# Three matmul passes reordered at the start of a product, and the last gates of a mixer in another order

## The diff under test

In the first half of `od_in`, `od_out`, `in20`, `in21`, `out20` and `out21` (`wide_half` with `first`), tiles 0-11 now go through all three passes, then tiles 12-15. Before, `out2` did tiles 0-11 of the first two passes, then 12-15 of the high pass, the whole low-weight pass and the last four tiles of the low-input pass; the other four products did one pass after the other over all 16 tiles. The operations are the same in number and size.

In the mixers of the second block the tanh of slot 25 comes ahead of the high parts and the weight split of `out2` on ScalarE; on VectorE the gate of slot 25, the low parts of tiles 8-11 and the low split of the first half's weights come ahead of the sums of slot 26, where before they came behind slots 26 and 27.

```diff
--- before.py
+++ after.py
@@ -769,7 +769,7 @@
 
                 pe.wait_ge(bank_free[u % R3], i * 4 + (2 * (u // R3) + 2))
                 pe.wait_ge(S["w_hi"], at(HALF0[name] + half + 1, k, i, 2))
-                early = 12 if name[:4] == "out2" else DT
+                early = 12
 
                 def from_high(first_, last):
                     for kk in range(first_, last):
@@ -786,21 +786,26 @@
                                    skip_group_check=True)
                     return last_
 
+                def from_low_weights(first_, last):
+                    for kk in range(first_, last):
+                        last_ = mm(main, WLO[half][:, kk, :], rhi[:, kk, :], start=False, stop=kk == DT - 1,
+                                   skip_group_check=True)
+                    return last_
+
                 if first:
                     from_high(0, early)
                     from_low(0, early)
-                    if early < DT:
-                        from_high(early, DT)
+                    pe.wait_ge(S["w_lo"], at(HALF0[name] + half + 1, k, i, 2))
+                    from_low_weights(0, early)
+                    from_high(early, DT)
+                    from_low_weights(early, DT)
+                    one = from_low(early, DT)
                 else:
                     for kk in range(DT):
                         mm(b[:, :], WHI[half][:, kk, :], pair(name, kk), start=kk == 0, stop=False,
                            skip_group_check=True)
-                pe.wait_ge(S["w_lo"], at(HALF0[name] + half + 1, k, i, 2))
-                for kk in range(DT):
-                    one = mm(main, WLO[half][:, kk, :], rhi[:, kk, :], start=False, stop=kk == DT - 1,
-                             skip_group_check=True)
-                if first and early < DT:
-                    one = from_low(early, DT)
+                    pe.wait_ge(S["w_lo"], at(HALF0[name] + half + 1, k, i, 2))
+                    one = from_low_weights(0, DT)
                 one.then_inc(S["g_done"], count)
 
             def both_halves(name, high, low, units):
@@ -2231,6 +2236,10 @@
                     A(PR[:, tile:tile + 2, :].rearrange("p a t -> p (a t)"), b[:, :], ACT.Copy)\
                         .then_inc(job_free(JOB[key]), 1)
 
+                def gate_input(s):
+                    act.wait_ge(S["scaled"], 46 * l + 46 - SLOTS + s + 1)
+                    A(G2[:, s % 3, :], SU[:, s % 3, 0, :], ACT.Tanh, scale=0.5).then_inc(S["g2_sig"], 1)
+
                 for s in range(SLOTS):
                     k, half = SLOT_PIECE + s // 2, s % 2
                     follow = (later, k + 1) if k + 1 < UNITS[later][0] else (f"out2{l}", 0)
@@ -2245,7 +2254,7 @@
                             act.wait_ge(S["g2_act"], 16 * l + s - GATE_SLOT - 2)
                         lows(later, k, half, 0, SU[:, s % 3, 0, :])
                     if s == SLOTS - 3:
-
+                        gate_input(s)
                         rhs(f"out2{l}", 2, 3)
                         split(f"out2{l}", 0, 0, 1, (0,))
                         act.wait_ge(S["g2_act"], 16 * l + s - GATE_SLOT - 1)
@@ -2292,9 +2301,8 @@
                         key = JOB[(f"dn{l}", j)]
                         act.wait_ge(job_free(key), freed(key))
                         A(RN[:, 2 * j:2 * j + 2, :], RN[:, 2 * j:2 * j + 2, :], ACT.Sqrt).then_inc(S["d_q"], 1)
-                    if s >= GATE_SLOT:
-                        act.wait_ge(S["scaled"], 46 * l + 46 - SLOTS + s + 1)
-                        A(G2[:, s % 3, :], SU[:, s % 3, 0, :], ACT.Tanh, scale=0.5).then_inc(S["g2_sig"], 1)
+                    if s >= GATE_SLOT and s != SLOTS - 3:
+                        gate_input(s)
                     if s in (17, 21):
                         rhs(f"out2{l}", (s - 17) // 4, (s - 17) // 4 + 1)
                 rhs(f"out2{l}", 3)
@@ -3296,11 +3304,14 @@
                     follow = (later, k + 1) if k + 1 < UNITS[later][0] else (f"out2{l}", 0)
                     if s < SLOTS - 2:
                         split(*follow, 0, 1, (half,))
+                    if s == SLOTS - 2:
+                        gate(s - 1)
+                        rhs(f"out2{l}", 2, 3)
+                        split(f"out2{l}", 0, 0, 1, (0,))
                     dst = PR[:, 2 * IN2_ORDER[k + IN2_FIRST] + half, :] if s < GATE_SLOT else SU[:, s % 3, 0, :]
                     add_low(later, k, half, 0, dst)
                     scaled(later, k, half, dst)
                     if s == SLOTS - 2:
-                        gate(s - 1)
                         gate(s)
                     if s in (18, 22):
                         rhs(f"out2{l}", (s - 18) // 4, (s - 18) // 4 + 1)
@@ -3322,9 +3333,7 @@
                             for q in range(2):
                                 one = stt(pe_[:, q, :], pe_[:, q, :], small[:, b3 + 6 + q:b3 + 7 + q], P2[:, (t - 1) % 3, q, :])
                         linked(one, S["t_p"], 20 * l + t + 1)
-                rhs(f"out2{l}", 2, 3)
                 gate(SLOTS - 1)
-                split(f"out2{l}", 0, 0, 1, (0,))
                 rhs(f"out2{l}", 3)
                 split(f"out2{l}", 0, 0, 1, (1,))
                 residual(f"out2{l}", xav, xav)
```

## The program it belongs to

```python
def dsa_mix(x, w_in, ...):                    # first block, layer 1
    c_q, c_kv, k_idx, w_idx = split_cols(x @ w_in, ODD_SIZES)      # product od_in
    ...                                       # its result goes through od_w_out: product od_out

for l in range(DEPTH):                        # second block
    h = rmsnorm(x, norm_g[l])
    proj = jnp.einsum('bsd,de->bse', h, w_in[l])                   # products in2<l>, ib<l>
    ...
    y = jnp.concatenate([ya * jax.nn.silu(a_g), yb * jax.nn.silu(b_g),
                         yc * jax.nn.silu(c_g)], axis=-1)          # 16 gates of 128 columns
    x = x + jnp.einsum('bse,ed->bsd', y, w_out[l])                 # product out2<l>
return rmsnorm(x, final_norm)
```

## Baseline

| | before |
|---|---|
| time, median of 3 | 3371.34 us (3370.7 to 3374.02) |
| profiled execution | 3376.65 us, its span 3374.9 us |
| TensorE busy | 3296.6 us (98%) |
| VectorE busy | 2225.4 us (66%) |
| ScalarE busy | 1696.1 us (50%) |
| granted TensorE clock, mean | 0.991 |
| chain that ended last | TensorE 90%, VectorE 6%, ScalarE 2%, issue 2% |

### Profiler output for the unedited kernel

How to read it: one execution, slowest core, us unless ns; L and a number is a source line. 1 busy time by engine, 2 the same in 40 slices (tenths; PEclk the granted TensorE clock), 3 DMA queues, 4 the chain that set the end, 5 groups by cost and what they waited for, 6 DMA issues and landing times.

```text
span 3374.9 us, 53928 instructions
## 1 busy us (share of the span) xinstructions
PE 3296.6 (98%) x21828; PEld 2912.8 (86%) x21828; DVE 2225.4 (66%) x2848; ACT 1696.1 (50%) x2130; POOL 0.2 (0%) x4
## 2 busy tenths in 40 slices
PE   9999999999999999999999999999999999999998
PEld 7888898888888888888888888888888888888887
DVE  6487767666676556555766666745576668656686
ACT  5574335656554335433465565633454455435553
POOL 0000000000000000000000000000000000000000
PEclk9999999999999999999999999999999999999999
DMA  7351144544545554432445454455543434444343
GB/s 274 144 198 64 53 178 153 193 184 189 188 173 187 189 192 173 173 125 99 151 175 199 177 196 179 171 193 187 191 180 133 193 129 168 178 163 184 129 157 119
DMA packets 45953, 563.67 MB, mean 167 GB/s; under 512 B 4928, under 2 KB 7120, under 8 KB 9296
## 3 DMA queue, kind: packets, MB, share of 16 engines
q1 hardware_dynamic: 45776, 561.12, 44.3%
HBM read 558.98 MB, written 2.12 MB: 166 GB/s over the span
## 4 chain that ended last, share of the span: by engine, by line
PE 90%; DVE 6%; ACT 2%; issue 2%; DMA 0%; DVEq 0%; SPq 0%; ACTq 0%
PE bank L796 39%; PE bank L800 21%; PE bank L905 10%; PE bank L910 5%; PE bank L939 3%; PE bank L923 2%; ACT spl_r L1671 1%; DVE spl_r L2323 1%; DVE ring L2323 1%; PE bank L726 1%; PE bank L730 1%; PE bank L724 1%; DVE xa L2323 1%; DVE xb L2323 1%; DVE scr L2323 1%
## 5 line engine op out<-in xcount | busy, mean ns | idle before, releaser
L2323 DVE TENSOR_TENSOR spl_r<-ring,spl_r 128x2048 fp32r<-128x2048 f32 (+2 forms) x423 | 947.1, 2240 | 490.2 <-ACT spl_r L1671 488.1
L796 PE MATMUL bank<-all_r,spl_r 128*128 128x512 f32 x4960 | 1200.6, 394 | 1.5 <-ACT spl_r L1671 1.3
L796 PEld LDWEIGHTS bank<-all_r,spl_r 128*128 128x128 f32 x4960 | 915.1, 188 | 190.9 <-issue 6.5
L1671 ACT ACTIVATE spl_r<-ring 128x2048 fp32r<-128x2048 f32 x407 | 779.6, 1916 | 577.3 <-PE bank L800 459.6
L800 PEld LDWEIGHTS bank<-all_r,spl_r 128*128 128x128 f32 x5008 | 644.0, 192 | 28.4 <-DVE spl_r L2323 4.3
L800 PE MATMUL bank<-all_r,spl_r 128*128 128x256 f32 x5008 | 651.8, 283 | 3.5 <-DVE spl_r L2323 3.5
L2323 DVE TENSOR_TENSOR dsp_r<-ring,dsp_r 128x1408 fp32r<-128x1408 f32 x126 | 204.8, 1625 | 217.5 <-ACT dsp_r L1671 217.4
L905 PE MATMUL bank<-scr_r,dsp_r 128*128 128x512 f32 x1386 | 339.3, 392 | 0.0
L1671 ACT ACTIVATE dsp_r<-ring 128x1408 fp32r<-128x1408 f32 x126 | 174.3, 1384 | 287.6 <-PE bank L910 287.4
L905 PEld LDWEIGHTS bank<-scr_r,dsp_r 128*128 128x128 f32 x1386 | 252.6, 189 | 47.5
L796 PE MATMUL bank<-scr_r,spl_r 128*128 128x512 f32 x1168 | 279.5, 391 | 1.2 <-ACT spl_r L1671 1.2
(11 more groups left out here) (426 smaller groups left out, 2797.9 us busy)
## 6 DMA issues: line engine op xcount, KB each, us to landing
ring<-in_up SPq DMA_DIRECT2D x88, 2048.0 KB, 8.1
ring<-in_down SPq DMA_DIRECT2D x64, 1408.0 KB, 6.0
ring<-in_ib SPq DMA_DIRECT2D x34, 2048.0 KB, 8.5
ring<-in_pg SPq DMA_DIRECT2D x16, 2048.0 KB, 8.7
ring<-in_out SPq DMA_DIRECT2D x16, 2048.0 KB, 7.7
ring<-in_in SPq DMA_DIRECT2D x12, 2048.0 KB, 8.4
ring<-in_ec SPq DMA_DIRECT2D x11, 2048.0 KB, 8.6
ring<-in_ea SPq DMA_DIRECT2D x8, 2048.0 KB, 10.6
```

The costliest lines, as they stand in the source:

```text
L796: mm(b[:, :], WHI[half][:, kk, :], pair(name, kk), start=kk == 0, stop=False, skip_group_check=True)
L1671: A(high[half], w[:, :, half * P:(half + 1) * P], ACT.Copy).then_inc(S["w_hi"], count)
L2323: return V.tensor_tensor(out, a, b, op)
```

## Expected

TensorE, busy 98% of the span, was taken to bound the kernel. Savings of 4.1 (od_in), 4.9 (in20) and 1.0 us (in21, od_out) make 10.0, less 1.6 at out2: 8.4 us saved, 3363.0 us, range 3359.5 to 3366.5.

## Measured

The kernel needs nearly the same time, 0.19% less.

The changed kernel takes 3367.28 us (median of 20 runs, 3363.62 to 3372.19); the kernel before, in 20 runs, 3374.07 us (3369.26 to 3379.69). The ratio is 0.9981, 95% interval 0.9975 to 0.9987: a gain of 0.19%, some 6.4 to 6.8 us, where 8.4 us was forecast. The profiled execution took 3370.85 us, its span is 3369.1 us, 5.8 us shorter than before.

A forecast was written before the change was run, and what follows sets the result against it.

The forecast's parts named there:

- the second term: Slow matmuls behind the idle wait at the start of od_in: 1.2 us more saved, if the slow stretch comes from it.
- the two terms: Savings at the starts of od_in, 4.1 us, and in20, 4.9 us, each from idling and the slow matmuls behind it.
- the small starts: Starts of in21 and od_out, idling about 0.35 and 0.8 us: 1.0 us saved for both.
- the size of the loss at `out2`: Two starts of out2: half ends about 0.5 us later, longer slow stretch; plus 0.8 us each, 1.6 us.
- The chain: Gate chain ahead of out2: added up, the last high parts come some 3.5 us later, with twelve matmuls behind them.
- the reason for the late parts: At out2, last gates come behind the 2.29 us VectorE weight split; slot 25's tanh delays the weights' high split.

## Looking back

### Why the forecast of the gain was near and the time was missed

**The main cause.** Four products start on an input whose last four tiles are late. Two of them, od_in and in20, left TensorE idle for 2.87 and 2.92 us each; the new order fills these waits with matmuls whose operands are already there. With the order changed in these four products alone, and the output product of the second block and its gates left as they were, the kernel ran at 0.9968 of the time before (0.9956 to 0.9980), 10.8 us less. The other part, the output product `out2` and the gates ahead of it, gave some of it back: alone it ran at 1.0015 (1.0006 to 1.0024), 5.1 us more. The whole change measured 0.9981 (0.9975 to 0.9987), 6.8 us between the medians, where the forecast had 10.0 us gained at the four starts, 1.6 us lost at the two of `out2`, and 8.4 us in all.

**Right: the idle time goes, and the slow stretch behind it too.** The forecast for od_in was 2.9 us of idling and 1.2 us of slow matmuls, 4.1 us; the traces show 3.95. For in20 it was 4.9 us, and 5.03 was measured. The forecast had made the second term depend on the idle time being its cause, and that holds: before, the granted clock behind the wait of od_in was 0.57 over 4 us; after, without the wait, it is 1.00. Of the two rows (window, its length, busy time of TensorE, its weight loads, VectorE, ScalarE and GpSimd, granted clock, share of the DMA engines, GB/s) the first is from before:

```profile
1382.00:1386.00 4.00, 4.00 (x21) 4.00 (x22) 3.42 (x2) 1.68 (x1) 0.00 (x0) 0.57 0.00 0
...
1381.00:1385.00 4.00, 3.95 (x31) 3.54 (x29) 2.59 (x4) 2.54 (x3) 0.00 (x0) 1.00 0.00 0
```

When the new wait at `out2` was filled with 24 more matmuls, the clock there stayed at 1.00 where it had been 0.50, and each start got shorter, 15.42 us against 17.80 and 16.50. The total time does not show these 3.5 us: it was 3366.03 us, a ratio of 0.9979 (0.9970 to 0.9989). The Trainium skill says in "TensorE: Matmul & The Clock Gate", section "What's actually happening", that the throttled state is the default and that activity releases it; these windows agree. That the two terms fit to 0.15 us is in part luck: in the trace of the kernel with only the `out2` part changed, these two starts have their old order and the same idle times, but the stretch of od_in was 1.1 us longer and that of in20 1.15 us shorter; their sum was the same within 0.1 us.

**Nearly right: the small starts.** in21 and od_out were counted at 1.0 us together; they gave 1.62.

**The step that failed: the size of the loss at `out2`.** The forecast was 0.8 us for each of its two starts, 1.6 us: 0.5 us by which the first half ends later, and 0.3 for a longer slow stretch. The traces show 2.4 and 1.4 us, 3.8 in sum, and the run with this part alone lost 5.1 us. The chain had been added up rightly: the last high parts of the input were to come 3.5 us later, and came 3.3 later (4.73 us behind the first matmul before, 7.88 after, and that matmul 0.19 later). What was too small is what a wait of 3.33 us brings behind it. Before, the waits at this place were 0.29, 1.14 and 0.50 us with matmuls between them. Behind the one long wait all twelve remaining matmuls of the half ran slow (1.22, 1.05 and 1.05 us for four each, where 0.64 to 0.74 is the full rate), and the low clock went on into the next half, whose first sixteen wide matmuls took 5.45 us in the one start and 4.14 in the other against 3.82. So the first half ended 0.8 and 1.1 us later, and the slow stretch in the next half cost 1.6 and 0.3 us more. Of the first, 0.8 us is the slow rate itself: from the first of the twelve to the next half it takes 2.73 us, and 1.91 us where the wait was filled. Without the slow matmuls both starts would have stayed near those of before, 15.42 us against 15.56 and 15.31.

**Half right: the reason for the late parts.** It was put down to the gates behind the weight split. With the gates in their old order and only the matmuls in the new one, the starts of `out2` took 16.04 and 16.01 us, between the 15.3 to 15.6 before and the 16.5 to 17.8 after. So the matmuls' new order costs there as well: TensorE waits 2.38 us for the low weights, with the last high tiles standing ready behind that pass. That kernel took 3367.97 us, 3.4 us more than with the four other products alone, from which only the order of the matmuls at `out2` parts it. The gates' new order adds 2.6 us to the stretches of the traces, but nothing that the total times show: 0.9981 with it and 0.9980 (0.9971 to 0.9989) without. How the loss divides in total time stays open.

**The range.** The forecast was 3363.0 us, 3359.5 to 3366.5; 3367.28 us is 0.8 us above the upper end. Of the 4.3 us to the forecast, about 1.6 come from the loss at `out2` (2.2 more than forecast by the traces, less 0.6 that the other starts gave beyond theirs), and 2.7 from the starting point: the sum was taken off 3371.34 us, the median of three runs, and in 20 runs the kernel before has 3374.07. Either alone would have left the time inside the range: 3374.07 less 8.4 is 3365.7, and 3371.34 less 6.8 is 3364.5. A gain of over 0.2% was given a chance of 0.70; 0.19% is just short of it, and the interval, 0.13 to 0.25%, holds both sides.

### What to carry to other kernels

Where a product starts on an input that is still being made, run every pass over the tiles that are there before the first matmul on a late tile; a wait removed counts more than its idle time, since the low clock behind it goes too (at od_in 1.1 us beside 2.87). But the order has to follow the operand that comes last at that place: at `out2` the low weights came last with the gates in their old order (a wait of 2.38 us in place of 1.14 and 0.50), and the gated tiles with the gates in the new one (3.33 us). When a reordering bundles places, read the arrival times at each of them, and price a wait of TensorE with the slow matmuls behind it.

### What the runs showed of the hardware

The clock's answer to a short wait isn't the same each time. In one execution the same waits of 0.29, 1.15 and 0.50 us stood ahead of sixteen matmuls in both layers; in windows of that kernel, with the four products alone changed, TensorE was granted the full clock behind them in the first layer and 0.55 in the second, for 1.5 us of difference (columns as in the windows above):

```profile
2848.00:2851.00 3.00, 3.00 (x23) 2.83 (x23) 2.76 (x2) 0.77 (x1) 0.00 (x0) 1.00 0.02 5
...
3260.00:3263.00 3.00, 3.00 (x17) 3.00 (x16) 2.70 (x2) 0.00 (x0) 0.00 (x0) 0.55 0.00 0
```

The Trainium skill, in "TensorE: Matmul & The Clock Gate", section "What's actually happening", calls the number of slow matmuls at a kernel's start "run-variable"; here the slow stretch behind a wait varies within one run as well. Behind the long wait it varies too: with the `out2` part alone changed, the eight matmuls behind a wait of 3.32 us in the first layer took 0.74 and 0.64 us for four each, the full rate, and the slow ones came behind them; in the second layer, behind 3.34 us, they took 1.22 and 1.05 us. The total times go roughly with the clock: of the changed kernel's 20 runs the one with a mean granted clock of 0.995 took 3363.62 us, and the two with 0.991 took 3370.85 and 3371.72, though the slowest, 3372.19, had 0.992. That spread is as wide as the whole gain.
